# Channel sums of key squares, bonus and variance: two fp32r passes over an operand split by ScalarE and GpSimd, in place of one fp32 product, in six wide parts

## The chip, the cores and the metric

The kernel runs on one core of a Trainium2 chip. The metric is the device time of one execution in microseconds; lower is better. Engines are named as the profile names them: PE is TensorE, DVE is VectorE, ACT is ScalarE, POOL is GpSimd, SP is the engine that issues most transfers.

## The reference

Two blocks are computed for a sequence of 512 positions and a width of 1024, all in fp32. The first has a pooling layer and a latent attention layer, the second a dilated attention, an RWKV-7 mixer and a gated convolutional feed-forward part. The change is in the RWKV-7 mixer, which has 16 heads of 64 channels. Three sums over the 64 channels of a head are taken in it:

```
kk = heads(k * k_k)
kk = kk / jnp.maximum(jnp.sqrt(jnp.sum(kk * kk, axis=-1, keepdims=True)), 1e-12)
...
mean = jnp.mean(y, axis=-1, keepdims=True)
var = jnp.mean(jnp.square(y - mean), axis=-1, keepdims=True)
y = ((y - mean) * lax.rsqrt(var + GN_EPS)).reshape(b, s, c) * lnx_w + lnx_b
bonus = (jnp.sum(r_h * k_h * r_k, axis=-1, keepdims=True) * v_h).reshape(b, s, c)
return ((y + bonus) * g).astype(z.dtype)
```

## The kernel before, in words

Tiles hold channels on the 128 partitions and the 512 positions along the row. The mixer works through eight pairs of heads; a pair fills 128 partitions. A sum over the channels of each head is a product with `same[64]`, a 128x128 matrix of ones in its two 64x64 diagonal blocks and zeros elsewhere. It is done in fp32.

The large products are done as three fp32r products of halves: each fp32 operand x is split into a rounded upper part (type fp32r) and the rest. Weights come in as strips `raws` (two buffers), and POOL splits every strip into `whi` and `wlo` (two buffers each of 128x2048): L722 rounds, L724 subtracts. A strip is split in two halves.

The order on each engine is written out by hand, and engines meet only at semaphores. Pair by pair, PE alternates between a *chain* (the scan of pair p in small 64x64 products, beside the preparation of pair p+1, which also has small products) and a *wide part* for pair q = p+2 with the *gates* behind it. PE's wide part (function `wide_part` of TensorE) holds: the low-rank products (L1393), 24 slices of three products (L1359 to L1361), of which slices 0 to 7 make the key into bank 1, slices 8 to 15 the receptance into bank 0 and slices 16 to 23 the value into bank 2, and between them the three sums: `variances(q - 2)` (L1414) after slice 1, `bonus_sums(q - 1)` (L1409) after slice 7, `key_norms(q)` (L1402) after slice 15. `gate(q - 2, ...)` stands after slice 19, and the gates (L1343) follow the wide part. The last wide part (q = 8) has no slices, and q = 1 is somewhat different; the change is in q = 2 to 7.

The operands of the three sums are `gn_sq` (the same memory as `inv_E16`; squares of the scan's output, written by ACT at the end of a chain), `Rr` (written by DVE as the last step of `decayed_keys`) and `sq` (squares of the key, written by ACT in `key_squares`, L2104).

POOL's list for pair q is: split strip 0 (key and receptance), split the low-rank weights, `split_gate(q - 2)` (L668 to L671, which waits for the DMA of `lg`), split strip 1 (value, 128x512 in each half), split strip 2 (gates, 128x1024 in each half). ACT issues the DMA of `lg` (`load_gate`) right behind its last step of a chain.

ACT's list for a wide part is: `load_gate`, two sigmoids (L2050, L2051), four exponentials (L2112 to L2116, behind DVE's log decays), key squares, deviations (L2120), key lengths (L2108). DVE's is: log decays (ending with L2690), key (L2633, L2635, L2675), bonus (L2723), receptance (L2633, L2635), `finished` for pair q - 2, value, key directions, `decayed_keys` (L2706 to L2718).

Of the kernel before, what the change touches and what calls it, by code (L numbers as in the profile page):

```python
# [219 lines left out]
def build(nc, a, out):  # L220

    with ExitStack() as ctx:
# [29 lines left out]
        ones = sb("ones", [P, P])  # L252
        same = {n: sb(f"same{n}", [P, P]) for n in (16, 32, 64)}
        upper1 = sb("upper1", [P, P])
# [18 lines left out]
        def tile(buf, i):  # L273
            return buf[:, i * S:(i + 1) * S]
# [161 lines left out]
        def lora_bank(q):  # L436

            return bank[5 if q else 3]

        def mix_slot(kind, i):  # L440
# [161 lines left out]
        def _(pool):  # L602
# [10 lines left out]
            G.memset(gneps_c[:, :], GN_EPS)  # L613
            for n in (16, 32, 64):
                G.memset(same[n][:, :], 1.0)
            G.iota(cinv[:, :].rearrange("p (g t) -> p g t", g=4), [[0, 4], [1, PAD]], base=1, channel_multiplier=0,
                   allow_small_or_imprecise_dtypes=True)
# [7 lines left out]
            for n in (16, 32, 64):  # L625
                v = same[n][:, :].rearrange("p (b c) -> p b c", c=n)
                G.affine_select(out=v, in_=v, compare_op=ALU.is_ge, fill=0.0, base=0,
                                pattern=[[-n, P // n], [0, n]], channel_multiplier=1)
                pool.drain()
                G.affine_select(out=v, in_=v, compare_op=ALU.is_ge, fill=0.0, base=n - 1,  # L630
                                pattern=[[n, P // n], [0, n]], channel_multiplier=-1)
# [52 lines left out]
            def split_gate(p):  # L684
# [182 lines left out]
        def _(pe):  # L867
# [510 lines left out]
            def lora_products(q):  # L1378
# [15 lines left out]
                mm.then_inc(sem("rk.lora"), 1)  # L1394

            def key_norms(q):
                pe.wait_ge(sem("rk.sq"), q + 1)
                if q == 0:
                    pe.wait_ge(sem("rk.sig"), 1)
                elif q >= 2:  # L1400
                    pe.wait_ge(sem("gn.q"), q - 1)
                M.matmul(bank[3][:, :], same[64][:, :], tile(sq, 0), start=True, stop=True)\  # L1402
                    .then_inc(sem("rk.ss"), 1)

            def bonus_sums(q):
                pe.wait_ge(sem("rk.bon"), q + 1)
                if q >= 2:
                    pe.wait_ge(sem("gt.taken"), 2 * q + 2)
                M.matmul(bank[6][:, :], same[64][:, :], Rr[:, :], start=True, stop=True)\  # L1409
                    .then_inc(sem("rk.bs"), 1)  # L1410

            def variances(p):
                pe.wait_ge(sem("gn.q"), p + 1)
                M.matmul(bank[4][:, :], same[64][:, :], gn_sq[:, :], start=True, stop=True).then_inc(sem("gn.v"), 1)  # L1414

# [15 lines left out]
            def wide_part(q):  # L1431

                def rkv(lo, hi):
                    for n in range(lo, hi):
                        rkv_slice(q, q % 2, n)

                lora_products(q)
                rkv(0, 2)
                if q >= 2:
                    variances(q - 2)  # L1440
                rkv(2, 8)
                if q >= 2:
# [12 lines left out]
                rkv(20, 24)  # L1455
                if q == 1:
                    key_norms(1)
# [325 lines left out]
        def _(act):  # L1783
# [309 lines left out]
            def mix_gates(i):  # L2093

                act.wait_ge(sem(f"mx.gates{i % 2}"), i // 2 * 64 + 64)
                for j in range(2):
                    for half in range(2):
                        g = mix_gate(i, j, half)
                        A.activation(g, g, ACT.Sigmoid, bias=col("b_gate_2", j * DT + i * 2 + half))\
                            .then_inc(sem("mx.sig"), 1)  # L2100

            def key_squares(q):
                act.wait_ge(sem("rk.kk"), q + 1)
                A.activation(tile(sq, 0), kk[:, :], ACT.Square).then_inc(sem("rk.sq"), 1)  # L2104

            def key_lengths(q):
# [16 lines left out]
            def wide_part(q):  # L2123
# [134 lines left out]
        def _(dve):  # L2258
# [22 lines left out]
            for r in HEAD_ROWS:  # L2281
                V.tensor_tensor(chunk_mask["up16"][r, :], upper1[r, r], same[16][r, r], ALU.mult)
                V.tensor_tensor(chunk_mask["low16"][r, :], lower1[r, r], same[16][r, r], ALU.mult)
                V.tensor_tensor(chunk_mask["step16"][r, :], same[32][r, r], same[16][r, r], ALU.subtract)
                V.tensor_tensor(chunk_mask["step32"][r, :], same[64][r, r], same[32][r, r], ALU.subtract)
                for name, x in (("up1", upper1), ("up0", upper0), ("id", ident)):
# [674 lines left out]
```

## Time and profile before

| What | Value |
|---|---|
| Time, median of 3 runs | 2105.91 us (2104.49 to 2105.93) |
| Profiled execution | span 2102.2 us, 39399 instructions |
| PE busy | 2040.5 us, 97% |
| DVE, POOL, ACT busy | 1213.7, 1100.3, 519.3 us |
| Mean granted clock of PE | 0.985 |

The span runs from the first to the last instruction of the profiled execution. For that execution the page gives the span as its only time of the whole, and 2105.91 less 2102.2 is 3.7 us for what lies around it. Busy shares are means over stages, and PE is busy in nearly all of them. PEclk is the granted clock in tenths of full speed.

### The profile page before, as it was taken

To read this page: it belongs to the slowest core of one execution; us is meant where nothing else is said; L and a number is where in the kernel's file an instruction comes from. 1 tells how busy PE (TensorE), PEld (TensorE's weight loads), DVE (VectorE), ACT (ScalarE), POOL (GpSimd) and SP (SyncE) were. 2 spreads that over 40 slices of the span, in tenths; PEclk is the share of its full clock that TensorE was granted. 3 is DMA by queue.
4 is the path that set the end of the run, shared out by engine and by line. 5 is a ranking of instruction groups with operands and counts; after the bars stand their busy time and mean duration, and the time that the engine had idled before them with its cause. 6 is when DMAs were issued, how large, how long until landed. Compare 5 with 4: busy or idle time off the path is not lost.

```text
span 2102.2 us, 39399 instructions
## 1 busy us (share of the span) xinstructions
PE 2040.5 (97%) x16125; PEld 1680.3 (80%) x16125; DVE 1213.7 (58%) x1560; ACT 519.3 (25%) x1113; POOL 1100.3 (52%) x857
## 2 busy tenths in 40 slices
PE   8999999899999999999998999999999999999998
PEld 6888787777877787778876888888886878888886
DVE  6888723466667655111059677777783846565423
ACT  2100002333334212223143122232223123323101
POOL 6777763443443454534547044323365656666663
PEclk9999999899999998999999999999999999999999
DMA  4333322144354422312322022111213422322231
GB/s 135 99 101 101 102 89 77 57 159 127 121 162 124 128 90 64 107 41 81 121 57 82 23 65 65 35 55 45 63 53 118 147 100 80 100 87 92 95 110 56
DMA packets 180472, 190.00 MB, mean 90 GB/s; under 512 B 8269, under 2 KB 161500, under 8 KB 180060
## 3 DMA queue, kind: packets, MB, share of 16 engines
q1 hardware_dynamic: 172288, 181.81, 27.3%
q10 hardware_dynamic: 8028, 5.94, 0.9%
q8 instruction: 118, 1.93, 0.4%
q14 instruction: 38, 0.31, 0.0%
HBM read 179.30 MB, written 8.44 MB: 89 GB/s over the span
## 4 chain that ended last, share of the span: by engine, by line
PE 63%; DVE 4%; DVEq 1%; ACT 1%; issue 0%; ACTq 0%
PE bank L883 8%; PE bank L885 8%; PE bank L884 8%; PE bank L1532 8%; PE bank L1493 3%; PE bank L1343 3%; PE bank L1359 2%; PE bank L1361 2%; PE bank L1360 2%; PE bank L1630 2%; PE bank L1265 1%; PE bank L1266 1%; PE bank L1267 1%; PE bank L1018 1%; PE bank L913 1%; PE bank L1232 1%
## 5 line engine op out<-in xcount | busy, mean ns | idle before, releaser
L724 POOL TENSOR_TENSOR wlo<-raws,whi 128x1024 fp32r<-128x1024 f32 (+5 forms) x312 | 677.7, 2172 | 46.6 <-issue 1.5
L722 POOL TENSOR_SCALAR whi<-raws 128x1024 fp32r<-128x1024 f32 (+5 forms) x312 | 331.2, 1062 | 337.7 <-PE bank L1020 183.9
L883 PE MATMUL bank<-hbuf,whi 128*128 128x512 f32 (+2 forms) x840 | 329.1, 392 | 0.0
L885 PE MATMUL bank<-hbuf,wlo 128*128 128x512 f32 (+2 forms) x840 | 327.4, 390 | 0.0
L884 PE MATMUL bank<-hbuf,whi 128*128 128x512 f32 (+2 forms) x776 | 302.7, 390 | 0.0
L645 POOL TENSOR_TENSOR spare<-ones 1x1 f32<-1x1 f32 x92 | 22.1, 240 | 347.3 <-PE bank L885 244.2
L883 PEld LDWEIGHTS bank<-hbuf,whi 128*128 128x128 f32 (+2 forms) x840 | 157.0, 187 | 35.2 <-POOL wlo L724 1.1
L885 PEld LDWEIGHTS bank<-hbuf,wlo 128*128 128x128 f32 (+2 forms) x840 | 156.9, 187 | 34.4
L884 PEld LDWEIGHTS bank<-hbuf,whi 128*128 128x128 f32 (+2 forms) x776 | 145.1, 187 | 31.0
L668 POOL TENSOR_SCALAR lg2L<-lg 128x128 fp32r<-128x128 f32 (+1 forms) x16 | 5.0, 311 | 222.4 <-DMA lg<-in_g 220.8
L2587 DVE TENSOR_REDUCE nmax<-bank 128x4 f32<-128x512 f32 (+3 forms) x40 | 21.1, 550 | 146.8 <-PE bank L1240 104.2
L1359 PE MATMUL bank<-hbuf,whi 128*128 128x512 f32 x192 | 85.4, 445 | 0.0
L1343 PE MATMUL bank<-hbuf,whi 128*128 128x512 f32 x256 | 79.7, 392 | 0.0
L1361 PE MATMUL bank<-hbuf,wlo 128*128 128x512 f32 x192 | 75.5, 393 | 0.0
L1360 PE MATMUL bank<-hbuf,whi 128*128 128x512 f32 x192 | 75.4, 392 | 0.0
L2434 DVE SCALAR_TENSOR_TENSOR adaacc<-adaw,vec,adaacc 128x768 f32<-128x768 f32 x56 | 71.5, 1277 | 5.7 <-issue 0.4
L883 PE MATMUL bank<-fH,whi 128*128 128x512 f32 x176 | 68.7, 390 | 0.0
L885 PE MATMUL bank<-fH,wlo 128*128 128x512 f32 x176 | 68.5, 389 | 0.0
L884 PE MATMUL bank<-fL,whi 128*128 128x512 f32 x176 | 68.5, 389 | 0.0
L1018 PE MATMUL bank<-hbuf,whi 128*128 128x512 f32 x160 | 66.7, 417 | 1.1 <-DVE y2L L2419 0.9
L913 PE MATMUL bank<-hbuf,whi 128*128 128x512 f32 x128 | 53.6, 419 | 11.9 <-DVE hbuf L848 5.9
L1020 PE MATMUL bank<-hbuf,wlo 128*128 128x512 f32 x160 | 62.8, 393 | 0.0
(523 smaller groups left out, 4673.4 us busy)
## 6 DMA issues: line engine op xcount, KB each, us to landing
adaw<-in_w_ada SPq DMA_DIRECT2D x64, 384.0 KB, 3.9
raws<-in_w_up SPq DMA_DIRECT2D x22, 1024.0 KB, 4.9
raws<-in_w_in SPq DMA_DIRECT2D x41, 512.0 KB, 3.9
raws<-in_w_in SPq DMA_DIRECT2D x18, 1024.0 KB, 5.0
raws<-in_pool_w_in SPq DMA_DIRECT2D x16, 1024.0 KB, 5.2
raws<-in_mla_w_in SPq DMA_DIRECT2D x10, 1024.0 KB, 6.1
raws<-in_pool_w_out SPq DMA_DIRECT2D x8, 1024.0 KB, 4.9
raws<-in_mla_w_out SPq DMA_DIRECT2D x8, 1024.0 KB, 5.5
```

Of the source, the lines that this page charges most:

```text
L722: G.tensor_scalar(h_, r_, 1.0, 1.0, ALU.mult, ALU.mult)
L724: G.tensor_tensor(l_, r_, f32(h_), ALU.subtract).then_inc(raw_split, 1)
L883: M.matmul(dst, wh, acts[k][0], start=(first and k == 0), stop=False)
L884: M.matmul(dst, wh, acts[k][1], start=False, stop=False)
L885: mm = M.matmul(dst, wl, acts[k][0], start=False, stop=(last and k == n - 1))
L913: M.matmul(bank[b][:, :], wh, acts[k][0], start=(k == 0), stop=False)
L1018: M.matmul(dst, wh, act[0], start=first, stop=False)
L1343: mm = M.matmul(dst[:, :], wl if i == 2 else wh, h_out[k][int(i == 1)], start=(k == 0 and i == 0), stop=(k == DT - 1 and i == 2))
L1359: M.matmul(bank[z][:, :], wh, h_out[k][0], start=(k == 0), stop=False)
L1360: M.matmul(bank[z][:, :], wh, h_out[k][1], start=False, stop=False)
L1361: mm = M.matmul(bank[z][:, :], wl, h_out[k][0], start=False, stop=(k == DT - 1))
L1532: mm = M.matmul(dst[rows, cs], left[rows, cs], R, start=(start is None or c == start), stop=True, skip_group_check=True)
```

## The change

Three things change.

1. In wide parts q = 2 to 7 each of the three sums is two fp32r products with `same64` (now of type fp32r): one of an upper part `hi` and one of a lower part `lo`. Both lie in a part of `whi` and `wlo` of buffer (q+1)%2 that the value strip leaves free. In q = 0, 1 and 8 and for the last pair the fp32 product stays.
2. ACT rounds the upper parts (`upper_sum`): variance and bonus behind the sigmoids, the key behind `key_squares`, there with a wait on `gn.v`. POOL subtracts the lower parts (`lower_sums`) in the order variance, bonus, key, all three ahead of its split of strip 2.
3. `variances(q - 2)` moves from behind slice 1 to behind slice 7, right ahead of `bonus_sums(q - 1)`.

```
-        same = {n: sb(f"same{n}", [P, P]) for n in (16, 32, 64)}
+        same = {n: sb(f"same{n}", [P, P]) for n in (16, 32)}
+        same64 = sb("same64", [P, P], F32R)
...
+        def sum_split(q, which):
+            cols = slice(3 * S, 4 * S) if which == "bonus" else slice(2 * S, 3 * S)
+            return whi[(q + 1) % 2][:, cols], wlo[(q + 1) % 2][:, cols]
...
+            def lower_sums(q):
+                for which, x in (("variance", gn_sq[:, :]), ("bonus", Rr[:, :]), ("key", tile(sq, 0))):
+                    hi, lo = sum_split(q, which)
+                    pool.wait_ge(sem("sum.hi"), sum_number(q, which))
+                    G.tensor_tensor(lo, x, f32(hi), ALU.subtract).then_inc(sem("sum.lo"), 1)
...
+                        if ph == "rkv" and j == 2 and i >= 2:
+                            lower_sums(i)
                         pool.wait_ge(raw_loaded[par], loaded_value(ph, i, j, m))
...
+            def head_sums(dst, q, which):
+                hi, lo = sum_split(q, which)
+                pe.wait_ge(sem("sum.lo"), sum_number(q, which))
+                M.matmul(dst[:, :], same64[:, :], hi, start=True, stop=False)
+                return M.matmul(dst[:, :], same64[:, :], lo, start=False, stop=True)
...
             def wide_part(q):
-                rkv(0, 2)
+                rkv(0, 8)
                 if q >= 2:
                     variances(q - 2)
-                rkv(2, 8)
-                if q >= 2:
                     pe.wait_ge(sem("inv.dve"), q * TAKEN_ALL)
                     bonus_sums(q - 1)
...
             def key_squares(q):
                 act.wait_ge(sem("rk.kk"), q + 1)
                 A.activation(tile(sq, 0), kk[:, :], ACT.Square).then_inc(sem("rk.sq"), 1)
+                if q >= 2:
+                    act.wait_ge(sem("gn.v"), q - 1)
+                    act.drain()
+                    upper_sum(q, "key", tile(sq, 0))
...
                     sigmoids(q)
+                    act.drain()
+                    upper_sum(q, "variance", gn_sq[:, :])
+                    act.wait_ge(sem("rk.bon"), q)
+                    upper_sum(q, "bonus", Rr[:, :])
```

`sum_number(q, which)` is 3(q-2) plus 1, 2 or 3 for variance, bonus and key, so each engine goes through the sums in that order.

The order on PE at the end of the key slices of pair q = 4, before (the place of the bonus sum; the variance sum stood six slices earlier, between an L1361 and an L1359 like these):

```order
L1359 MATMUL bank1<-hbuf,whi0 128x512
L1360 MATMUL bank1<-hbuf,whi0 128x512
L1361 MATMUL bank1<-hbuf,wlo0 128x512
L1409 MATMUL bank6<-Rr,same64 128x512 [waits gt.taken,rk.bon,inv.dve]
L1359 MATMUL bank0<-hbuf,whi0 128x512 [waits bank_taken0]
L1360 MATMUL bank0<-hbuf,whi0 128x512
```

The same place on PE now (bank 4 takes the variance, bank 6 the bonus; L1380 to L1382 are the slices):

```order
L1380 MATMUL bank1<-hbuf,whi0 128x512
L1381 MATMUL bank1<-hbuf,whi0 128x512
L1382 MATMUL bank1<-hbuf,wlo0 128x512
L1421 MATMUL bank4<-whi1,same64 128x512 [waits sum.lo,gn.q]
L1422 MATMUL bank4<-wlo1,same64 128x512
L1421 MATMUL bank6<-whi1,same64 128x512 [waits gt.taken,sum.lo,rk.bon,inv.dve]
L1422 MATMUL bank6<-wlo1,same64 128x512
L1380 MATMUL bank0<-hbuf,whi0 128x512 [waits bank_taken0]
```

Two sums of two products each now stand in front of the receptance slices, and both wait for POOL through `sum.lo`.

The order on POOL for pair q = 4 before, from the end of `split_gate` over the value strip (L722 and L724, 128x512) to the first half of the gate strip:

```order
L668 TENSOR_SCALAR lg2L<-lg2 32x128
L670 TENSOR_TENSOR lg2L<-lg2,lg2L 32x128
L671 TENSOR_SCALAR lg2H<-lg2 32x128
L722 TENSOR_SCALAR whi1<-raws 128x512 [waits products_done,raw_loaded1]
L724 TENSOR_TENSOR wlo1<-raws,whi1 128x512
L722 TENSOR_SCALAR whi1<-raws 128x512
L724 TENSOR_TENSOR wlo1<-raws,whi1 128x512
L722 TENSOR_SCALAR whi0<-raws 128x1024 [waits products_done,raw_loaded0]
L724 TENSOR_TENSOR wlo0<-raws,whi0 128x1024
```

And now:

```order
L743 TENSOR_SCALAR whi1<-raws 128x512 [waits products_done,raw_loaded1]
L745 TENSOR_TENSOR wlo1<-raws,whi1 128x512
L743 TENSOR_SCALAR whi1<-raws 128x512
L745 TENSOR_TENSOR wlo1<-raws,whi1 128x512
L712 TENSOR_TENSOR wlo1<-inv_E16,whi1 128x512 [waits sum.hi]
L712 TENSOR_TENSOR wlo1<-Rr,whi1 128x512 [waits sum.hi]
L712 TENSOR_TENSOR wlo1<-sq,whi1 128x512 [waits sum.hi]
L743 TENSOR_SCALAR whi0<-raws 128x1024 [waits products_done,raw_loaded0]
L745 TENSOR_TENSOR wlo0<-raws,whi0 128x1024
```

The three subtractions L712 stand behind both halves of the value strip.

The order on ACT for pair q = 4 now, from the sigmoids to the deviations (L2140 is new in three places; the rest stood in this order before):

```order
L2086 ACTIVATE lwd<-bank5,pcol1 128x512 [waits rk.lora]
L2087 ACTIVATE inv<-bank7,pcol1 128x512
L2140 CAST whi1<-inv_E16 128x512
L2140 CAST whi1<-Rr 128x512 [waits rk.bon]
L2078 DMA lw2<-in_w2_2 64x128
L2078 DMA lw2<-in_a2_2 64x128
L2156 ACT_TABLE_LOAD
L2156 ACTIVATE epos<-cc 128x512 [waits rk.lp]
L2157 ACTIVATE fade0<-fade0 128x7
```

Two roundings now stand ahead of ACT's exponentials; the third, of the key, stands between the key squares and the deviations.

## Rows read from the trace of the kernel before

**Rows 1.** The page: busy time by engine, and the granted clock in 40 slices.

```profile
PE 2040.5 (97%) x16125; PEld 1680.3 (80%) x16125; DVE 1213.7 (58%) x1560; ACT 519.3 (25%) x1113; POOL 1100.3 (52%) x857
...
PEclk9999999899999998999999999999999999999999
```

**Rows 2.** Windows, wide part and gates of q = 4: length, then busy us by engine.

```profile
1337.68:1370.53 32.85, 32.85 (x142) 25.03 (x139) 27.05 (x31) 9.53 (x14) 22.99 (x21) 1.00 0.25 69
```

**Rows 3.** Waits in the same stretch: us in total, times, longest.

```profile
POOL lg2L L668 <- DMA lg<-in_g: 31.6, 1, 31.6
...
POOL whi L722 <- PE bank L1361: 5.8, 2, 4.8
ACT epos L2112 <- DVE lwd L2690: 4.4, 1, 4.4
...
DVE Rr L2633 <- PE bank L1361: 1.4, 1, 1.4
```

**Rows 4.** Timeline of PE around the bonus sum, q = 4: start, us.

```profile
1344.83 0.39 PE L1361 MATMUL bank<-hbuf,wlo 128*128 128x512 f32 x1
1345.06 1.02 PE L1409 MATMUL bank<-Rr,same 128*128 128x512 f32 x2
1345.51 0.79 PE L1359 MATMUL bank<-hbuf,whi 128*128 128x512 f32 x1
1346.14 0.39 PE L1360 MATMUL bank<-hbuf,whi 128*128 128x512 f32 x1
1346.37 0.40 PE L1361 MATMUL bank<-hbuf,wlo 128*128 128x512 f32 x1
```

**Rows 5.** Timeline of POOL, q = 4: gate weights, value strip, gate strip.

```profile
1338.74 0.30 POOL L668 TENSOR_SCALAR lg2L<-lg 128x128 fp32r<-128x128 f32 x1 [31.56 <-DMA lg<-in_g]
...
1341.46 0.62 POOL L722 TENSOR_SCALAR whi<-raws 128x512 fp32r<-128x512 f32 x1 [0.23 <-issue]
1342.22 1.29 POOL L724 TENSOR_TENSOR wlo<-raws,whi 128x512 fp32r<-128x512 f32 x1
1343.48 1.53 POOL L722 TENSOR_SCALAR whi<-raws 128x512 fp32r<-128x512 f32 x1
1345.15 1.79 POOL L724 TENSOR_TENSOR wlo<-raws,whi 128x512 fp32r<-128x512 f32 x1
1351.72 1.04 POOL L722 TENSOR_SCALAR whi<-raws 128x1024 fp32r<-128x1024 f32 x1 [4.78 <-PE bank L1361]
```

**Rows 6.** Timelines of ACT and DVE in the wide part, q = 4.

```profile
1341.21 0.68 ACT L2051 ACTIVATE inv<-bank,pcol 128x512 f32<-128x512 f32 x1
...
1349.68 0.63 ACT L2104 ACTIVATE sq<-kk 128x512 f32<-128x512 f32 x1
...
1346.89 0.68 DVE L2690 TENSOR_TENSOR lwd<-cc,lwd 128x512 f32<-128x512 f32 x1
```

**Rows 7.** Timelines at q = 2 (first two rows) and q = 7 (last two).

```profile
1221.33 0.79 PE L1359 MATMUL bank<-hbuf,whi 128*128 128x512 f32 x1
1223.40 1.34 POOL L724 TENSOR_TENSOR wlo<-raws,whi 128x512 fp32r<-128x512 f32 x1
...
1531.54 1.79 POOL L724 TENSOR_TENSOR wlo<-raws,whi 128x512 fp32r<-128x512 f32 x1
1531.91 0.79 PE L1359 MATMUL bank<-hbuf,whi 128*128 128x512 f32 x1
```

**Rows 8.** Timeline, DVE's and PE's way to the next chain, q = 4.

```profile
1351.60 0.75 DVE L2633 TENSOR_SCALAR Rr<-bank,pcol 128x512 f32<-128x512 f32 x1 [1.35 <-PE bank L1361]
...
1372.49 0.68 DVE L2715 SCALAR_TENSOR_TENSOR rT<-Rr,epos 128x512 f32<-128x512 f32 x1
...
1373.38 1.10 PE L1532 MATMUL bank<-aT,bT 64*64 64x64 f32 x32
```

**Rows 9.** Timeline and windows (length, PE, PEld, DVE, ACT, POOL busy, PEclk) around idle PE.

```profile
1139.68 1.78 PE L1409 MATMUL bank<-Rr,same 128*128 128x512 f32 x2 [3.37 <-DVE Rr L2718]
...
1140.02:1143.43 3.41, 3.41 (x8) 2.04 (x7) 2.00 (x3) 3.38 (x5) 1.83 (x1) 0.50 0.15 34
1143.43:1145.20 1.77, 1.77 (x8) 1.11 (x6) 1.59 (x3) 0.07 (x1) 0.00 (x0) 1.00 0.90 268
409.50:412.98 3.48, 3.48 (x8) 2.78 (x9) 0.00 (x0) 0.35 (x1) 0.00 (x0) 0.50 0.01 5
1177.08:1179.44 2.36, 0.00 (x0) 0.00 (x0) 2.13 (x3) 0.00 (x0) 0.00 (x0) 1.00 0.37 141
1179.44:1183.00 3.56, 3.09 (x96) 2.95 (x96) 1.80 (x3) 0.00 (x0) 0.00 (x0) 1.00 0.02 5
```

More of the change, by code:

```diff
@@ L438, in lora_bank, with sum_number @@
             return bank[5 if q else 3]
+        def sum_split(q, which):
+            cols = slice(3 * S, 4 * S) if which == "bonus" else slice(2 * S, 3 * S)
+            return whi[(q + 1) % 2][:, cols], wlo[(q + 1) % 2][:, cols]
+        def sum_number(q, which):
+            return 3 * (q - 2) + ("variance", "bonus", "key").index(which) + 1
         def mix_slot(kind, i):
@@ L613, in _ @@
             G.memset(gneps_c[:, :], GN_EPS)
-            for n in (16, 32, 64):
+            for n in (16, 32):
                 G.memset(same[n][:, :], 1.0)
+            G.memset(f32(same64[:, :]), 1.0)
             G.iota(cinv[:, :].rearrange("p (g t) -> p g t", g=4), [[0, 4], [1, PAD]], base=1, channel_multiplier=0,
@@ L625, in _ @@
             for n in (16, 32, 64):
-                v = same[n][:, :].rearrange("p (b c) -> p b c", c=n)
-                G.affine_select(out=v, in_=v, compare_op=ALU.is_ge, fill=0.0, base=0,
+                v = (same64 if n == 64 else same[n])[:, :].rearrange("p (b c) -> p b c", c=n)
+                x = f32(v) if n == 64 else v
+                G.affine_select(out=v, in_=x, compare_op=ALU.is_ge, fill=0.0, base=0,
                                 pattern=[[-n, P // n], [0, n]], channel_multiplier=1)
                 pool.drain()
-                G.affine_select(out=v, in_=v, compare_op=ALU.is_ge, fill=0.0, base=n - 1,
+                G.affine_select(out=v, in_=x, compare_op=ALU.is_ge, fill=0.0, base=n - 1,
                                 pattern=[[n, P // n], [0, n]], channel_multiplier=-1)
@@ L1401, in key_norms @@
                     pe.wait_ge(sem("gn.q"), q - 1)
-                M.matmul(bank[3][:, :], same[64][:, :], tile(sq, 0), start=True, stop=True)\
-                    .then_inc(sem("rk.ss"), 1)
+                if q >= 2:
+                    head_sums(bank[3], q, "key").then_inc(sem("rk.ss"), 1)
+                else:
+                    M.matmul(bank[3][:, :], f32(same64[:, :]), tile(sq, 0), start=True, stop=True)\
+                        .then_inc(sem("rk.ss"), 1)
             def bonus_sums(q):
@@ L1408, in bonus_sums @@
                     pe.wait_ge(sem("gt.taken"), 2 * q + 2)
-                M.matmul(bank[6][:, :], same[64][:, :], Rr[:, :], start=True, stop=True)\
-                    .then_inc(sem("rk.bs"), 1)
+                if 1 <= q < PAIRS - 1:
+                    head_sums(bank[6], q + 1, "bonus").then_inc(sem("rk.bs"), 1)
+                else:
+                    M.matmul(bank[6][:, :], f32(same64[:, :]), Rr[:, :], start=True, stop=True)\
+                        .then_inc(sem("rk.bs"), 1)
             def variances(p):
                 pe.wait_ge(sem("gn.q"), p + 1)
-                M.matmul(bank[4][:, :], same[64][:, :], gn_sq[:, :], start=True, stop=True).then_inc(sem("gn.v"), 1)
+                if p < PAIRS - 2:
+                    head_sums(bank[4], p + 2, "variance").then_inc(sem("gn.v"), 1)
+                else:
+                    M.matmul(bank[4][:, :], f32(same64[:, :]), gn_sq[:, :], start=True, stop=True)\
+                        .then_inc(sem("gn.v"), 1)
             def gate(p, bonus_taken):
@@ L2100, in mix_gates, with upper_sum @@
                             .then_inc(sem("mx.sig"), 1)
+            def upper_sum(q, which, x):
+                A.copy(sum_split(q, which)[0], x).then_inc(sem("sum.hi"), 1)
             def key_squares(q):
@@ L2104, in key_squares @@
                 A.activation(tile(sq, 0), kk[:, :], ACT.Square).then_inc(sem("rk.sq"), 1)
+                if q >= 2:
+                    act.wait_ge(sem("gn.v"), q - 1)
+                    act.drain()
+                    upper_sum(q, "key", tile(sq, 0))
             def key_lengths(q):
@@ L2284, in _ @@
                 V.tensor_tensor(chunk_mask["step16"][r, :], same[32][r, r], same[16][r, r], ALU.subtract)
-                V.tensor_tensor(chunk_mask["step32"][r, :], same[64][r, r], same[32][r, r], ALU.subtract)
+                V.tensor_tensor(chunk_mask["step32"][r, :], f32(same64[r, r]), same[32][r, r], ALU.subtract)
                 for name, x in (("up1", upper1), ("up0", upper0), ("id", ident)):
```

## The prediction

> **What bounds the kernel now.** I read the busy shares of the page first, then the stretch that the change touches. PE is busy 97% of the span and no other engine is above 58% [rows 1]. That is a mean, so the stretch decides: a window over the wide part and the gates of q = 4 shows PE busy in all of its 32.85 us [rows 2]; the windows of the other five parts read the same. The waits of that stretch name no wait of PE on another engine; POOL, ACT and DVE wait for PE or for each other [rows 3]. So in these six stretches the time is the sum of PE's instructions, and work taken from PE shortens the kernel, but any wait put into PE's list lengthens it one for one. The question is therefore whether the operands are ready when PE asks for them.
>
> **What is taken from PE.** In the timeline around the bonus sum [rows 4] the last key product starts at 1344.83 and its neighbours of the same kind lie 0.23 apart (1346.14 to 1346.37), so the sum has its turn at 1345.06. The product behind it ends at 1345.51 + 0.79 = 1346.30, and such a product is shown as 0.39 long, so its turn began at 1345.91. The fp32 sum takes 0.85 us of PE; two fp32r products take 2 x 0.23 = 0.46. The gain is 0.39 a sum, 18 x 0.39 = 7.0 us if nothing else happened. I read the products of the changed sums as costing the same as the slices, since type and shape (128x128 by 512) are the same.
>
> **Where POOL is.** POOL goes through one list. Its wait for the gate weights of pair q - 2 ends at 1338.74, a DMA that ACT issues only at a chain's end, so the list is tied to the end of the chain in every part. Then come the six small operations and the value strip, whose last subtraction ends at 1345.15 + 1.79 = 1346.94 [rows 5]. The three new subtractions stand behind it. PE without the variance sum at its old place is through with the key slices at 1345.06 - 0.85 = 1344.21 [rows 4]. So PE asks for the variance's lower part 2.7 us before POOL even begins it. Before the change POOL then idled for 4.78 us [rows 5]: it has the time, but too late for PE.
>
> Price of a subtraction of 128x512: 1.29 us in one row and 1.79 in another [rows 5], the same instruction. In the second, DVE was running too, and DVE has an operation with two SBUF operands at 1346.89 to 1347.57 [rows 6], just where the first new one starts. I take 1.79 for the first and 1.29 for the second, 3.1 together; the ends are 2.6 and 3.6. (SBUF — State Buffer of the Trainium skill, section "SBUF: two separate sides", says why one row can be longer: VectorE operations with two SBUF inputs and GpSimd share a port pair under an exclusive lock for the whole instruction. The rows agree; by the rule alone the first new subtraction starts only at 1347.57, which gives the same 3.1 or 3.2.)
>
> Then the sum for q = 4: the bonus's lower part is there at 1346.94 + 3.1 = 1350.04; the variance's two products run inside the wait; the bonus's two take 0.46; the receptance slices begin at 1350.5 instead of 1345.91, 4.6 later. For the handover from POOL to PE I add nothing; it is small beside the ends. At q = 7 the strip ends at 1533.33 and the slices resumed at 1531.91 + 0.79 - 0.39 = 1532.31, 1.02 apart, and at q = 4 it is 1.03 [rows 5, 4, 7]. At q = 2 it is 1224.74 against 1221.73, 3.0 apart [rows 7]. The five others lie between 1.0 and 1.3, mean 1.1. Sum over six: 3.0 + 5 x 1.1 + 6 x (3.1 + 0.46) = 8.5 + 21.4 = **29.9 us**.
>
> **The key sum.** ACT's squares end at 1350.31 [rows 6]; a rounding of that length (0.63) and a subtraction of 1.29 make its lower part ready at about 1352.3, perhaps 1 us later. PE, already late, comes to it at 1350.5 + 24 x 0.23 = 1356.0. No wait, and 0.39 is saved. But not all of it counts: DVE goes from the receptance (taken at 1351.60, after a wait for PE) without a break to rT, which ends at 1373.17, and PE's first product that needs it starts at 1373.38 [rows 8]. The slack is 0.2, and DVE moves with the receptance. So 0.2 a part, **-1.2 us**.
>
> **ACT and the rest cost nothing.** The two roundings behind the sigmoids (0.63 each, by L2104) fill part of 4.4 us in which ACT waits for DVE's log decays [rows 3]; without that cover they would push exponentials, key squares and key sum by 1.3. The wait on `gn.v` in ACT's key step is over by then (variance done at about 1349). Behind it is queued only the deviation step, which DVE needs after the receptance, now at 1356. The gate strip's split waits for the receptance's products anyway, as before (4.78 us of idle), so it, the next strips, their DMAs and the gates shift together with PE. The work before the mixer and behind its last wide part is untouched.
>
> **The clock.** PE will stand still for about 4.5 us, do two products, and wait again for about 0.8 us. Three rows show what such a pause brings. After 3.37 us without work PE ran at a granted clock of 0.50, the 1.2 GHz level, for 3.41 us, eight products instead of the about fifteen of full clock; after a pause of 4.15 us it did the same for 3.48 us; after one of 2.36 us the clock stayed at 1.00 [rows 9]. Eight products at 0.43 instead of 0.23 are 1.6 us lost. Here the second wait lies inside that stretch and costs nothing, and part of the lower stretch may already fall in the pause. I take 1.2 a part, between 0 and 1.6, and 3.2 if a second stretch follows: **+7.2 us**. (TensorE: Matmul & The Clock Gate of the Trainium skill, section "Why this matters for your kernels", speaks against this change: long idle gaps between matmul bursts bring the clock down to its lower level. The two longer pauses of this trace agree. Ignoring the rule the sum would be 28.7, with it 35.9.)
>
> **Sum.** 29.9 - 1.2 + 7.2 = 35.9 us. The profiled execution has a span of 2102.2, 3.7 below the median of 2105.91; the shift is the same on either, so the median becomes 2105.9 + 35.9 = **2142**.
>
> **The rivals.**
> - *The pause costs no clock* (chance 0.14). The lower stretch could fall into the pause. Then 28.7 us, 2134.6; with the short price of subtractions (2.6) 2131.6. Against it: both pauses over 3.3 us in rows 9 were followed by lower clock on work.
> - *Two stretches of lower clock* (0.14). The pause, a short burst and a second pause are more idle than any row in 9. Then 28.7 + 19 = 48, 2154; with subtractions at 3.6 the figure is 2157.
> - *POOL is there in time* (0.04), the other side. One mechanism: POOL's ends in the trace are rough, and if it were really through with value strip and two subtractions when PE is through with the key slices, PE would never wait. Price: 0.39 twice and 0.2 for the key, 1.0 a part, 6 us gained, 2100. It decides only where POOL is 1346.94 + 3.1 - 1344.21 = 5.8 us earlier than rows 5 say, and the key's part must be 1.7 us earlier as well (1352.3 against 1350.6). If only the first two were in time, the key's wait would eat the gain and end at about 2109. Against it: PE's own strips wait on the same POOL ends and the next POOL row follows each end directly.
> - *The wait is given back later* (0.03). Another engine might hold the end of each stretch, so that a late PE costs less. Slack to DVE is 0.2 and PE's stretch is dense [rows 2, 8], so nothing takes up 4 us; it would give anything down to 2106.
>
> **How the numbers follow.** The forecast, 2142, has 0.65; its own range is 2136 to 2148. With the no-clock and two-stretch rivals at 0.14 each the range 2129 to 2156 holds about 0.88 of it; its ends are the short and long prices. What differs by less than 0.2% (4 us) cannot be told from no change here. Slower by more than that 0.94, within it 0.03, faster 0.03.
>
> **What would show it.** In the profile after, PE's waits should have a line for the new sums, held up by POOL's L712, near 5 us a part in two waits (1348.73 - 1344.21 = 4.5 and about 0.8), some 34 us in all with the 2 us more of q = 2, and none for the key. POOL's variance subtraction should start right behind the value strip's end and the pause sit between the last L1382 of the key and L1421 into bank 4. The granted clock should read 0.5 for about 3.4 us behind the pauses, and the mean clock fall below 0.985. The receptance's step on DVE should wait some 5 us instead of 1.35. An fp32r sum should take 0.46 of PE. The forecast is wrong if POOL splits the value strip earlier in relation to PE than before, if the pair's stretch (32.85 us) grows by less than 3 us, or if the chain between the stretches changes length.

## The result and the profile after

The changed kernel takes 2146.14 us (median of 4 runs, 2142.98 to 2147.29) against 2105.52 us for the kernel before: ratio 1.0189, 95% interval 1.0177 to 1.0202, so 40.6 us slower. The profiled execution has a span of 2145.6 us, 43.4 above that of before: it was the slowest of its four runs (2147.29), and that of before probably the fastest of its four (2104.49), since in every execution on record with both numbers the time is only 1.7 to 2.1 us above the span, not 3.7. The forecast adds a shift to the median and does not hang on this.

The page of the changed kernel (busy time by engine; granted clock in 40 slices):

```profile
PE 2050.7 (96%) x16125; PEld 1690.7 (79%) x16125; DVE 1221.7 (57%) x1560; ACT 530.0 (25%) x1131; POOL 1121.0 (52%) x875
...
PEclk9999999899999999999999999999999999999999
```

PE has not less but 10 us more busy time than in [rows 1], although 18 sums are cheaper, and the mean clock is 0.976 instead of 0.985. Both point at the lower clock, though no slice of the page shows it: a slice is 54 us long. The waits of the changed kernel between 1200 and 1640 us (us in total, times, longest):

```profile
DVE Rr L2681 <- PE bank L1382: 37.2, 6, 7.2
...
PEld bank L1421 <- issue: 34.9, 12, 5.2
...
PE bank L1421 <- POOL wlo L712: 28.8, 8, 4.8
...
POOL wlo L712 <- ACT whi L2140: 10.3, 6, 1.7
```

PE, which waited for nobody in these parts before [rows 3], now waits for GpSimd's subtraction L712. The weight loads have no releaser named, but they are the same twelve places. The forecast had some 34 us of waits here; the first of the two in each part came out as forecast (4.5 to 4.8), the second is 0.0 to 0.5 instead of 0.8. DVE's receptance step, 1.4 before, waits for PE 6.2 us a part. The timelines of POOL and then PE at q = 4:

```profile
1356.51 0.62 POOL L743 TENSOR_SCALAR whi<-raws 128x512 fp32r<-128x512 f32 x1 [0.23 <-issue]
1357.28 1.29 POOL L745 TENSOR_TENSOR wlo<-raws,whi 128x512 fp32r<-128x512 f32 x1
1358.54 1.52 POOL L743 TENSOR_SCALAR whi<-raws 128x512 fp32r<-128x512 f32 x1
1360.21 1.77 POOL L745 TENSOR_TENSOR wlo<-raws,whi 128x512 fp32r<-128x512 f32 x1
1361.94 1.78 POOL L712 TENSOR_TENSOR wlo<-inv_E,whi 128x512 fp32r<-128x512 f32 x1
1363.69 1.27 POOL L712 TENSOR_TENSOR wlo<-Rr,whi 128x512 fp32r<-128x512 f32 x1
1366.68 1.28 POOL L712 TENSOR_TENSOR wlo<-sq,whi 128x512 fp32r<-128x512 f32 x1 [1.72 <-ACT whi L2140]
```

```profile
1359.01 0.39 PE L1382 MATMUL bank<-hbuf,wlo 128*128 128x512 f32 x1
1363.87 0.47 PE L1421 MATMUL bank<-whi,same 128*128 128x512 f32 x1 [4.47 <-POOL wlo L712]
1364.18 0.40 PE L1422 MATMUL bank<-wlo,same 128*128 128x512 f32 x1
1365.11 0.77 PE L1421 MATMUL bank<-whi,same 128*128 128x512 f32 x1 [0.53 <-POOL wlo L712]
1365.67 0.63 PE L1422 MATMUL bank<-wlo,same 128*128 128x512 f32 x1
1366.10 0.63 PE L1380 MATMUL bank<-hbuf,whi 128*128 128x512 f32 x1
```

The value strip ends at 1361.98, the variance's lower part at 1363.72, and PE's first product of it starts at 1363.87; PE had been through with the key slices since 1359.2. From the second pair on a product is shown as up to 0.77, then 0.63, instead of 0.39 long, and products follow each other at 0.43 instead of 0.23. Windows of the changed kernel at q = 3 (length; busy us of PE, PEld, DVE, ACT, POOL; PEclk): the pause, what follows it, and the slices after that.

```profile
1290.55:1295.24 4.69, 0.01 (x2) 0.03 (x1) 4.46 (x6) 1.27 (x4) 4.54 (x5) 0.76 0.11 22
1295.24:1299.83 4.59, 4.55 (x10) 3.21 (x11) 1.96 (x3) 3.73 (x6) 2.36 (x2) 0.50 0.69 206
1299.83:1304.07 4.24, 4.24 (x20) 3.45 (x20) 0.00 (x0) 0.14 (x1) 0.00 (x0) 1.00 0.02 4
```

Ten products in 4.59 us at a granted clock of 0.50, twenty in 4.24 us at 1.00.

**Where the 43.4 us lie.** I measured each stretch from its first low-rank product to the first product of the next chain. Before, the six take 32.84 each (one is 32.87), 197.1 together. After, they take 39.2, 38.9, 38.5, 40.1, 39.4 and 38.8, 234.9 together: +37.8. By step, each product counted from where its turn begins: the receptance slices start 31.5 later in all (1366.10 in part 4, which is 5.2 later than before), and 3.2 of that are the bonus's two products at the lower clock (0.99 a pair instead of 0.46); the slices themselves take 8.7 longer in all; the rest of a part is 0.4 shorter, 2.4 in all. Each of the six chains behind them is 0.7 longer, 4.1 in all. The last 1.5 us stand where nothing was changed, most of it a stretch of clock 0.50 ahead of the first changed part that this execution has and that of before has not.

### The profile page after: what moved, and what is told of

The parts are those of the page before. It is cut to its first block, busy times and chain, and to the rows that moved or that the text cites. A ratio compares the mean times of both kernels' runs of the same rounds, so it can differ in the third digit from the quotient of the medians.

```text
span 2145.6 us, 39458 instructions
## 1 busy us (share of the span) xinstructions
PE 2050.7 (96%) x16125; PEld 1690.7 (79%) x16125; DVE 1221.7 (57%) x1560; ACT 530.0 (25%) x1131; POOL 1121.0 (52%) x875
## 4 chain that ended last, share of the span: by engine, by line
PE 48%; issue 11%; POOL 3%; DVE 3%; POOLq 2%; DVEq 1%; ACT 0%; ACTq 0%
PE bank L904 8%; PE bank L905 8%; PE bank L906 8%; PE bank L1529 3%; POOL wlo L745 2%; PE bank L1380 1%; PE bank L1381 1%; PE bank L1382 1%; POOLq L744 1%; PE bank L1286 1%; PE bank L1287 1%; PE bank L1288 1%; PE bank L1568 1%; PE bank L1039 1%; PE bank L1253 1%
## 5 line engine op out<-in xcount | busy, mean ns | idle before, releaser
L1380 PE MATMUL bank<-hbuf,whi 128*128 128x512 f32 x192 | 81.7, 425 | 0.0
L1382 PE MATMUL bank<-hbuf,wlo 128*128 128x512 f32 x192 | 78.1, 407 | 0.0
L783 ACT ACTIVATE sq<-xT 128x512 f32<-128x512 f32 x24 | 15.2, 632 | 193.0 <-DVE xT L2399 143.5
```

The source lines that it names most:

```text
L1380: M.matmul(bank[z][:, :], wh, h_out[k][0], start=(k == 0), stop=False)
L1382: mm = M.matmul(bank[z][:, :], wl, h_out[k][0], start=False, stop=(k == DT - 1))
```

## The experiments

The diffs show only the core of each edit. Times are medians; ratios are to the kernel before on the same chip.

### The move alone

In the kernel before:

```
-                rkv(0, 2)
+                rkv(0, 8)
                 if q >= 2:
                     variances(q - 2)
-                rkv(2, 8)
```

> The kernel before with the variance sum moved behind slice 7, still one fp32 product; nothing is split. Theory A (the loss is PE waiting for POOL's subtractions): the move costs nothing, since ACT uses the variance only after its key squares, 5 us later: 2105.5, within 2 us. Rival B (the move delays deviations and with them DVE's group norm): slower by several us, with ACT's deviation step waiting for L1414.

Measured: 2104.9 us, ratio 0.9997 (0.9988 to 1.0006). The move costs nothing by itself; rival B falls. A part is 32.8 long as before.

### The pause filled with products

```
             def head_sums(dst, q, which):
                 hi, lo = sum_split(q, which)
+                if which == "variance":
+                    for n in range(18):
+                        M.matmul(dst[:, :], same64[:, :], hH[n % DT], start=True, stop=True)
```

> The changed kernel with 18 extra fp32r products of a ready operand (18 x 0.23 = 4.1 us) on PE in front of the variance sum, into the bank that the variance sum then starts anew; they fill the pause of about 4.6 us and change no result. Theory A with the clock term (r slices 8.7 us longer over six parts and bonus products at 0.43 because the clock is at 0.50 behind the pause): the stretches of clock 0.50 vanish from the wide parts, the receptance slices take 5.5 us again and the time falls by about 9 us, to 2137. Rival C (those slices are longer for another reason, or the clock falls whatever PE does there): no change, 2146, or longer because the extra products delay the sums.

Measured: 2142.4 us, ratio 1.0167 (1.0153 to 1.0181), 3.7 us less than the changed kernel, and not 9. Windows at q = 3, the whole part and its receptance slices:

```profile
1283.63:1321.00 37.37, 36.29 (x160) 28.25 (x156) 27.62 (x29) 11.30 (x17) 26.31 (x24) 1.00 0.22 61
1296.81:1302.28 5.47, 5.47 (x26) 4.51 (x25) 0.69 (x1) 2.85 (x4) 1.29 (x1) 1.00 0.21 63
```

The clock stays at 1.00 and the slices take 5.47 (6.61 in the changed kernel's part q = 3, 5.48 before), while PE's wait ends no earlier. In five of six parts no stretch of lower clock is left, and the receptance slices give back 7.9 of their 8.7 us. So that loss is the clock's, and it comes from the pause. The size of the whole missed since in parts 2, 4 and 7 the DMA of `lg` landed late, and POOL with it:

```profile
1353.43 0.30 POOL L680 TENSOR_SCALAR lg2L<-lg 128x128 fp32r<-128x128 f32 x1 [34.53 <-DMA lg<-in_g]
```

This is 2.5 us behind the start of part 4 (1350.94); it was 2.7 and 3.4 in parts 2 and 7, and 1.1 to 1.2 in parts 3, 5 and 6 (parts by their q); POOL's later operations also met DVE's at other places. What POOL is late, PE now is late. In the kernel before, `lg` came as late in part 2 (2.8 us behind its start) and the part was 32.84 us long all the same. The parts are 37.3 to 37.5 where `lg` came in time, and 38.6, 38.7 and 40.8 where not (the last has the one stretch of lower clock too).

### The key sum back in fp32

```
-                if q >= 2:
-                    head_sums(bank[3], q, "key").then_inc(sem("rk.ss"), 1)
-                else:
-                    M.matmul(bank[3][:, :], f32(same64[:, :]), tile(sq, 0), start=True, stop=True)\
-                        .then_inc(sem("rk.ss"), 1)
+                M.matmul(bank[3][:, :], f32(same64[:, :]), tile(sq, 0), start=True, stop=True)\
+                    .then_inc(sem("rk.ss"), 1)
```

The key's rounding, its subtraction and their waits go too.

> The changed kernel with the key sum back as one fp32 product; variance and bonus stay split. The prediction had the key's part as a gain of 0.2 us a part: it then should be 1.2 us slower than the changed kernel, 2147.3. The trace after shows PE waiting 0.6 us for DVE's rT at every chain's start, because a GpSimd operation released earlier by PE lengthens a VectorE step from 0.75 to 1.57. If that is the cause, the key's part costs 0.28 a part, the wait for rT goes away with it and the time falls by 1.7 us to 2144.5, with wide parts 0.4 longer and chains 0.7 shorter.

Measured: 2144.52 us, ratio 1.0182 (1.0168 to 1.0195), 1.6 us less than the changed kernel. The two kernels were not measured side by side and their ranges overlap, so I go by the lengths in the traces: from the key sum to the chain 19.13 us as before (18.72 in the changed kernel), the chains behind 29.25 again (29.94). The cause stands on DVE. The changed kernel, then this one, the same step of DVE and the first operation of POOL's next strip:

```profile
1380.56 1.58 DVE L2781 SCALAR_TENSOR_TENSOR inv_DA<-inv_DA,pcol,bonus 128x512 f32<-128x512 f32 x1
...
1380.56 1.05 POOL L743 TENSOR_SCALAR whi<-raws 128x1024 fp32r<-128x1024 f32 x1 [0.62 <-PE bank L1382]
```

```profile
1378.68 0.75 DVE L2774 SCALAR_TENSOR_TENSOR inv_DA<-inv_DA,pcol,bonus 128x512 f32<-128x512 f32 x1
...
1379.07 1.28 POOL L743 TENSOR_SCALAR whi<-raws 128x1024 fp32r<-128x1024 f32 x1 [1.02 <-PE bank L1382]
```

With the key in fp32r PE ends the value slices 0.4 earlier in relation to DVE, POOL, which waits for that, starts its next strip earlier, and its operation then begins together with this step of DVE, which takes 1.58 instead of 0.75; with the key in fp32 the step is half done when POOL starts. DVE's way from the receptance to rT grows from 21.6 to 22.0 us, and PE waits for it at the chain (0.5). The key's part is a loss of 0.3 us a part.

### The key sum alone

```
-  for which, x in (("variance", gn_sq[:, :]), ("bonus", Rr[:, :]), ("key", tile(sq, 0))):
+  for which, x in (("key", tile(sq, 0)),):
```

Variance and bonus are fp32 products, the variance behind slice 7.

> The changed kernel with only the key sum split; variance and bonus are fp32 products again (variance behind slice 7). PE is then not late, so it meets the key's lower part as it comes: squares end at 1350.3, rounding and subtraction make it 1352.3 in the time of the trace before, PE asks at 1351.4. Theory A: a wait of 0.9 us on L712 less the 0.39 gained, 0.5 a part, 3 us in all: 2108.5, and no stretch of lower clock in the wide parts. Rival D (waiting is only in the first two sums, the key is free): 2104.3.

Measured: 2111.69 us, ratio 1.0023 (1.0014 to 1.0032). That is 3.2 us above theory A and clear of rival D. PE waits for the key's lower part in five of six parts, about 1.0 to 1.3 each instead of 0.9, and no wide part has lower clock:

```profile
1292.55 0.47 PE L1421 MATMUL bank<-whi,same 128*128 128x512 f32 x1 [1.00 <-POOL wlo L712]
```

The split key costs even where PE is not late. In part 2, the one without the wait, the exchange seen in the changed kernel stands again: the part is 0.4 shorter and the chain behind it 0.7 longer. In the whole change this wait is hidden, because PE is already 4 us behind.

### The variance sum back behind slice 1

```
-                rkv(0, 8)
+                rkv(0, 2)
                 if q >= 2:
                     variances(q - 2)
+                rkv(2, 8)
```

> The changed kernel with the variance sum (two fp32r products) at its old place behind slice 1. Theory A: the lower part comes no earlier, so PE stands still already behind slice 1, for about 9 us, and does the other six key slices (18 products, 4.1 us) only then; the bonus's part is there by that time. The receptance starts 2.5 us later than in the changed kernel, and the whole is about 15 us slower than it, 2161, with lower clock behind the longer pause. Rival (the pause is a fixed cost wherever it lies): 2146.

Measured: 2168.56 us, ratio 1.0301 (1.0285 to 1.0317), 22 us slower than the changed kernel, where theory A had 15 and the rival nothing. PE stands still for up to 8.8 us and the clock stays lower for 6.8 to 10.2 us, now over key slices:

```profile
PE bank L1421 <- POOL wlo L712: 52.3, 6, 8.8
```

The move, neutral alone, was worth 22 us within the change. The price is no fixed cost of the new sums; it is where PE stands when POOL is late.

### The subtractions ahead of the value strip

```
                             if i >= 2:
                                 split_gate(i - 2)
+                                lower_sums(i, ("variance", "bonus"))
...
-                            lower_sums(i)
+                            lower_sums(i, ("key",))
```

> The changed kernel with GpSimd's subtractions of variance and bonus in front of the value strip, behind the gate weights, instead of behind the value strip; ScalarE and the key as changed. Theory A (PE waits because the subtractions stand behind 5.3 us of value strip): the pause of 4.6 us shrinks to two waits of under 1 us, set by ScalarE's rounding and VectorE's scan on the shared port, the clock stays at 1.00, and the time falls by some 30 us to about 2114. Rival E (the place in GpSimd's list does not matter, since PE or ScalarE sets the time): within 5 us of 2146.

Measured: 2111.24 us, ratio 1.0028 (1.0017 to 1.0038): 34.9 us of the 40.6 are gone by a change of place alone. PE's waits are:

```profile
1348.29 0.47 PE L1424 MATMUL bank<-whi,same 128*128 128x512 f32 x1 [0.41 <-POOL wlo L714]
...
1349.53 0.47 PE L1424 MATMUL bank<-whi,same 128*128 128x512 f32 x1 [0.53 <-POOL wlo L714]
```

A third wait, 0.3 a part, stands at the key sum. The parts are 33.6 long at a clock of 1.00. Rival E falls. What is left of the loss, 5.7 us by the medians, stands in the parts with 0.75 each. The three waits are shown as 1.2 us of idle time, but each costs PE some 0.24 more: the row of the product ahead is 0.39 long where its turn is 0.23, and the first product behind a wait has a turn of 0.31. That makes 1.9 less the 1.2 that three cheaper sums save.

### Subtractions ahead of the gate weights, twice

```
                 if more:
+                    act.drain()
+                    upper_sum(q, "variance", gn_sq[:, :])
+                    act.wait_ge(sem("rk.bon"), q)
+                    upper_sum(q, "bonus", Rr[:, :])
                     sigmoids(q)
-                    act.drain()
-                    upper_sum(q, "variance", gn_sq[:, :])
-                    act.wait_ge(sem("rk.bon"), q)
-                    upper_sum(q, "bonus", Rr[:, :])
...
                             if i >= 2:
+                                lower_sums(i, ("variance", "bonus"))
                                 split_gate(i - 2)
```

> As the last, and ScalarE rounds variance and bonus ahead of its sigmoids (where it waits 1.6 us for VectorE's columns) and GpSimd subtracts them ahead of the gate weights' split. Both lower parts are then ready 3 us before PE asks. Theory A: no wait in the first two sums, 0.8 a part gained there; the key sum still has to wait, as in the run with the key alone, and gives the gain back: about 2110, PE waiting some 1.7 us a part on the key's L712. Rival: the key's wait is hidden and the time is 2100.

Measured: 2138.95 us, ratio 1.0148 (1.0134 to 1.0163). With the key as one fp32 product:

> As the last, with the key sum as one fp32 product. Theory A: nothing waits, PE saves 2 x 0.39 a part, VectorE has 1.35 us of slack ahead of the receptance: 6 x 0.79 = 4.7 us faster than before, about 2101. Rival F (the value strip, which now ends 2.5 us later on GpSimd, becomes PE's next wait): a wait at slice 16 of up to 1 us a part and no gain, 2106.

Measured: 2121.3 us, ratio 1.0067 (1.0054 to 1.008). Both expectations fail, and neither rival had it. The first two sums do go through without a wait in both (0.93 us from the last key slice to the first receptance slice). But the key sum now waits, 4.0 to 5.8 us a part in the first, where 1.7 was forecast, and, for the squares themselves, 1.2 in part 2 and 2.2 in the others in the second:

```profile
PE bank L1424 <- POOL wlo L714: 26.2, 6, 5.8
```

```profile
PE bank L1429 <- ACT sq L2140: 12.2, 6, 2.2
```

In the second kernel three of the five waits of 2.2 us are followed by 3.4 us at a clock of 0.50, and those parts are 36.1 us long; the other two are 34.5. The trace of DVE and of POOL (of the first of the two, q = 4) shows why the squares are late:

```profile
1351.99 1.22 DVE L2705 COPY pcol<-vec 128x3 f32<-128x3 f32 x1
1353.13 0.16 DVE L2707 COPY pcol<-vec 128x7 f32<-128x7 f32 x1
1353.20 0.14 DVE L2708 COPY pcol<-one_minus_ka 128x1 f32<-128x1 f32 x1
1353.26 1.20 DVE L2709 COPY pcol<-one_minus_mu 128x3 f32<-128x3 f32 x1
...
1351.90 1.29 POOL L714 TENSOR_TENSOR wlo<-inv_E,whi 128x512 fp32r<-128x512 f32 x1 [31.54 <-ACT whi L2143]
1353.14 1.30 POOL L714 TENSOR_TENSOR wlo<-Rr,whi 128x512 fp32r<-128x512 f32 x1
```

Copies of three columns take 1.2 us each where POOL's subtractions of 1.3 us lie over them, and each ends with its subtraction (1353.21 and 1353.19, 1354.46 and 1354.44); the two short copies stand where one subtraction gives way to the next. ACT's sigmoids wait for these columns (2.4 us instead of 1.6), DVE's log decays for the sigmoids, and the key squares for the log decays: from part 3 on the squares start 14.3 to 14.6 us behind a part's start in the two kernels, instead of 12.0 to 12.3. (SBUF — State Buffer of the Trainium skill, section "SBUF: two separate sides", calls the port pair that VectorE and GpSimd share an exclusive lock for a whole instruction; of VectorE it names operations in a two-port mode and those with two SBUF inputs. The slow copies fit such a lock, 0.17 before and 1.22 beside a subtraction; that they run in such a mode no run here shows.) What the trace alone does not rule out is that ACT's two roundings, which stand ahead of its sigmoids now, make them late; the run with subtractions behind the gate weights, further down, settles that.

### The first of the two with the key sum behind the gate product

```
-                    key_norms(q)
                 rkv(16, 20)
                 if q >= 2:
                     gate(q - 2, q)
+                    key_norms(q)
```

(e7 is the first kernel of the pair above.)

> As e7, with the key sum (two fp32r products) moved behind the gate product of slice 20, where its lower part has long been ready. Theory A: PE saves 3 x 0.39 a part, but VectorE's chain to rT follows the receptance alone, so beyond 0.79 only the slack of 0.2 less what the earlier strip costs VectorE on the shared port can be gained: 2100 to 2102, with a wait for rT of 0.2 to 0.7 at each chain's start. If the third saving counts in full: 2098.4.

Measured: 2123.66 us, ratio 1.0081 (1.0069 to 1.0093). PE no longer waits for the key, but DVE still ends rT 2 us late, and most of the loss moves to the chain:

```profile
PE bank L1570 <- DVE rT L2765: 12.2, 6, 3.8
...
PE bank L1367 <- POOL wlo L747: 3.6, 5, 0.7
...
PE bank L1383 <- POOL wlo L747: 2.6, 1, 2.6
```

The other two lines are waits for strips that POOL now splits later: the gate strip in five parts, and in part 2 the value strip, which is the wait that rival F named. Five of the six pauses of 2.0 to 3.8 us in this stretch were also followed by 3.4 us at a clock of 0.50, so the loss is more than the waits.

### Two sums split, subtractions behind the gate weights, key in fp32

This is the second of the pair above, with:

```
-                                lower_sums(i, ("variance", "bonus"))
                                 split_gate(i - 2)
+                                lower_sums(i, ("variance", "bonus"))
```

The key sum stands behind `gate(q - 2, q)`, as in the last, so two things differ from the second of the pair.

> Variance and bonus as fp32r pairs behind slice 7; ScalarE rounds them ahead of its sigmoids; GpSimd subtracts them behind the gate weights' split, so after VectorE's column copies and ahead of the value strip; the key sum is one fp32 product behind the gate product. The two earlier runs with subtractions ahead of the gate weights lost because GpSimd held VectorE's column copies (0.17 and 0.26 us became 1.23 and 1.20), which pushed sigmoids, log decays and key squares back by 2 us. If that is the cause, the columns take 0.2 each again here, PE waits at most a few tenths in the first two sums, nothing waits for the key, and up to 4.7 us are gained: 2101 to 2104. If it is not, the time stays near 2120.

Measured: 2102.32 us, ratio 0.9983 (0.9974 to 0.9992), 3.4 us faster than before; the ranges of the two overlap (2099.80 to 2104.54, 2104.28 to 2107.44), but the interval of the ratio leaves out 1. No sum waits; the timeline at q = 4 and the window of the part:

```profile
1344.28 0.39 PE L1381 MATMUL bank<-hbuf,wlo 128*128 128x512 f32 x1
1344.50 0.40 PE L1420 MATMUL bank<-whi,same 128*128 128x512 f32 x1
1344.74 0.39 PE L1421 MATMUL bank<-wlo,same 128*128 128x512 f32 x1
1344.97 0.40 PE L1420 MATMUL bank<-whi,same 128*128 128x512 f32 x1
1345.20 0.39 PE L1421 MATMUL bank<-wlo,same 128*128 128x512 f32 x1
1345.43 0.39 PE L1379 MATMUL bank<-hbuf,whi 128*128 128x512 f32 x1
```

```profile
1338.04:1369.97 31.93, 31.93 (x143) 25.04 (x139) 26.96 (x30) 10.67 (x16) 26.27 (x23) 1.00 0.25 71
```

Against [rows 2] a part is 0.9 shorter. And DVE's columns are quick again:

```profile
1277.55 0.17 DVE L2693 COPY pcol<-vec 128x3 f32<-128x3 f32 x1
...
1277.77 0.16 DVE L2697 COPY pcol<-one_minus_mu 128x3 f32<-128x3 f32 x1
```

ACT waits 0.4 for them, with its two roundings still ahead of the sigmoids, so the roundings were not the cause and the subtractions over the copies were. The squares start 12.7 to 12.9 behind a part's start instead of 14.6. The place of the key sum has a share in the result too: at its old place PE would have asked at about 12.9 (7.4 + 24 x 0.23), and the squares end at 13.4 to 13.6, so it would have waited some 0.5 us (an estimate).

### All three split, at the same places

As the last, with the key split again: ACT rounds it behind its squares and POOL subtracts it ahead of the gate strip.

```
-                M.matmul(bank[3][:, :], f32(same64[:, :]), tile(sq, 0), start=True, stop=True)\
-                    .then_inc(sem("rk.ss"), 1)
+                    head_sums(bank[3], q, "key").then_inc(sem("rk.ss"), 1)
```

> As the last with the key sum as two fp32r products behind the gate product too. Theory A: PE saves 0.39 a part more, but VectorE's way to rT is the limit and GpSimd's third subtraction is one more holder of the shared port: no faster than the last, 2101 to 2106, with PE waiting for rT at the chains' starts. If PE alone counted: 2 us faster than the last.

Measured: 2115.05 us, ratio 1.0042 (1.0028 to 1.0055), 12.7 us slower than with two sums split and outside the range expected. Four of six wide parts are the shortest of all kernels, 31.6 us, but the chains behind the first five are 0.7 to 3.8 us longer:

```profile
PE bank L1570 <- DVE rT L2765: 10.7, 6, 2.5
```

(Two of these chains also have a stretch of 3.4 us at a clock of 0.50.) On DVE the deviation comes late from ACT (behind the key's rounding), and a step meets POOL's strip:

```profile
1296.93 3.35 DVE L2779 RECIPROCAL inv_E<-inv_E 128x512 f32<-128x512 f32 x1 [1.32 <-ACT inv_E L2166]
...
1301.44 2.73 DVE L2783 SCALAR_TENSOR_TENSOR inv_DA<-inv_DA,pcol,bonus 128x512 f32<-128x512 f32 x1
```

With the key in fp32 the wait for ACT is 0.61 and the step takes 0.75; the two together make rT 2.0 later from a part's start (36.0 and 34.0 in part 3). No run takes ACT's rounding and POOL's operation apart. Part 2 also had a late first pair of sums (3.96 us between key and receptance slices): the DMA of `lg` landed 2.9 us behind the part's start there, against 1.1 with two sums split, and the subtractions stand behind it. The profiled execution was the slowest of the five (2118.67), so it shows somewhat more than the 12.7.

## Why the prediction was right, and where it was off

- **What bounds the parts** held: a wait put into PE's list was not given back anywhere. The subtractions' place gave back 34.9 of 40.6 us, which shows the mechanism and not only argues it.
- **The fp32 sum at 0.85 and a pair at 0.46** held: at full clock two pairs take 0.93 from the last key slice to the first receptance slice.
- **POOL's arithmetic** held. Subtractions were 1.78 and 1.27 in every part (1.79 and 1.29 taken). The wait before the first pair was 4.5 to 4.8 by the trace (4.5 forecast for q = 4). The sum of the shift was 29.9 forecast and 31.5 measured. The difference is the bonus's two products at lower clock (0.99 instead of 0.46, 3.2 in all) and the handover from POOL to PE taken at nothing (0.15 from 1363.72 to 1363.87, 0.9 in all), less the longer start of part 2, which did not come again (`lg` landed 1.1 us behind its start instead of 2.8: 2.0 less), and 0.1 a part of the subtractions. A term that belonged to one execution hid part of what was missing elsewhere, and that is luck.
- **The clock** held in kind, and its size was too small: 7.2 us forecast, and measured 8.7 in the receptance slices and 3.2 in the bonus's products, 11.9 together. That is 2.0 a part, above the 0 to 1.6 that the prediction allowed one stretch. The filled pause shows that it comes from the pause. The step behind the size is the stretch of 3.4 us, taken from [rows 9]: five parts had one of 6.8 us, of which 1.2 to 2.3 lay in the pause in four of them and nothing in part 5, which lost most. (TensorE: Matmul & The Clock Gate of the Trainium skill, section "HAM oscillation — how this bites in real kernels", describes a kernel whose pauses for DMA bring the lower clock back each time; here all six pauses did so.)
- **The key sum** is the step that failed, with its sign: "So 0.2 a part, -1.2 us". The prediction named a chain of another length as a sign that it would be wrong, and the chains did change, by 0.7. Measured, the key's part is 0.4 shorter in the wide part and 0.7 longer in the chain, +0.3 a part, 1.7 in all. I had seen that DVE's slack was 0.2, but had taken DVE's way to rT as fixed. It is not: POOL's next strip starts with PE's last value slice, and when that comes earlier by 0.4, POOL lies over another step of DVE.
- **The sum**: by the profiled pair, 31.5 + 8.7 + 1.7 and 1.5 outside the changed parts are 43.4 against 35.9 forecast; by the medians it is 40.6, which is why 2146 still lies in the forecast's own range of 2136 to 2148.
- **ACT and the rest at nothing** held in the change itself, since PE was late. The wait of ACT for the log decays, 4.4 before, was still 3.1 to 3.5 with two roundings ahead.
- **The rival with POOL in time** was priced at 6 us gained for three sums. Two sums split with the lower parts in time gave 3.4 by the medians and 0.9 a part (5.5 in six) in the trace; the rest of the difference lies outside the changed parts. Its warning that the key would eat the gain held too: the two kernels with subtractions ahead of the gate weights lost by the key, though by way of DVE's columns and not as I had written it.

## What to carry to other kernels

Before an operand is split to save passes on a dense TensorE, look up when each helper's list reaches the new work: two subtractions behind 5.5 us of unrelated work on GpSimd cost 35 us more than the same two ahead of it, five times the 7.0 that the cheaper products could save. A short operation on GpSimd is not free where VectorE is on a path that others wait for; look which operations of VectorE it will lie over. Ask of each sum by itself whether the helpers' extra work fits: two of three here gained 3.4 us, and adding the third, for whose operand PE did not even wait any more, lost 12.7 with the work that it put on ScalarE and GpSimd.

## What the runs showed of the hardware that was not expected

- Three-column copies on VectorE took 1.22 and 1.20 us instead of 0.17 and 0.16 beside GpSimd subtractions of 1.3 us, each ending with its subtraction, and moved a chain of three engines by some 2 us.
- A pause of TensorE of 4.5 to 4.8 us brought a granted clock of 0.50 for 6.8 us in five cases and 3.4 us in one; the lower clock began inside the pause in four parts and on the work behind it in two. It cost 2.0 us of work a pause on average.
- Shorter pauses brought the lower clock too, and not each time: three of five waits of 2.2 us at the key sum, and three of four of 2.0 to 2.1 at the chain, were followed by 3.4 us at 0.50. In [rows 9] a pause of 2.36 was not.
- The landing of one small DMA (`lg`, 1.1 to 3.4 us behind the part's start in one execution) went straight to TensorE as soon as the new sums hung behind it on GpSimd; before, the latest, at 2.8 us, had no effect on the part's length.
